# A two-block transformer kernel: delta-rule masks kept as half-wide blocks, sparse scores in pairs of 64 rows

**Profile.** How to read it: one execution, slowest core, us unless ns; L and a number is a source line. 1 busy time by engine, 2 the same in 40 slices (tenths; PEclk the granted TensorE clock), 3 DMA queues, 4 the chain that set the end, 5 groups by cost and what they waited for, 6 DMA issues and landing times.

```text
span 2231.3 us, 33504 instructions
## 1 busy us (share of the span) xinstructions
PE 2118.4 (95%) x12487; PEld 1747.1 (78%) x12487; DVE 1397.3 (63%) x2225; ACT 1076.6 (48%) x1871; POOL 280.6 (13%) x411
## 2 busy tenths in 40 slices
PE   7999899999999999899999999989989889999997
PEld 6887678888887888788888888867768877677673
DVE  6767446777778646554433456648847767656664
ACT  5565535666666534542322343744333344445552
POOL 1001001211111000000000000781411110011101
PEclk9999999999999999999999999999999989999999
DMA  5322433222223513143323142131010033479995
GB/s 196 119 67 27 103 103 90 78 62 81 64 64 138 170 57 114 55 135 106 101 93 97 57 152 101 38 123 64 32 48 2 3 106 122 191 267 415 416 399 189
DMA packets 163935, 270.25 MB, mean 121 GB/s; under 512 B 10889, under 2 KB 135129, under 8 KB 153945
## 3 DMA queue, kind: packets, MB, share of 16 engines
q1 hardware_dynamic: 159481, 252.70, 33.5%
q0 software_dynamic: 4320, 15.73, 1.9%
HBM read 236.95 MB, written 31.46 MB: 120 GB/s over the span
## 4 chain that ended last, share of the span: by engine, by line
PE 78%; DVE 8%; ACT 6%; DVEq 3%; issue 2%; DMA 1%; POOL 1%; POOLq 1%; ACTq 0%; SPq 0%
PE ps L185 19%; PE ps L187 19%; PE ps L186 19%; PE ps L4010 3%; DVE arena L3032 1%; PE ps L1787 1%; PE ps L1809 1%; PE ps L1251 1%; ACT pair L411 1%; PE ps L3974 1%; PE ps L3958 1%; ACT pair L1855 1%; DVE ring L3551 1%; PE ps L1226 1%; DVEq L3031 1%
## 5 line engine op out<-in xcount | busy, mean ns | idle before, releaser
L187 PE MATMUL ps<-pair,pair 128*128 128x512 f32 (+4 forms) x2024 | 753.7, 372 | 0.0
L185 PE MATMUL ps<-pair,pair 128*128 128x512 f32 (+4 forms) x1768 | 681.2, 385 | 13.2 <-DVE pair L437 6.2
L186 PE MATMUL ps<-pair,pair 128*128 128x512 f32 (+4 forms) x1768 | 680.4, 385 | 0.0
L187 PEld LDWEIGHTS ps<-pair,pair 128*128 128x128 f32 x2024 | 383.0, 189 | 66.0
L185 PEld LDWEIGHTS ps<-pair,pair 128*128 128x128 f32 x1768 | 335.4, 190 | 77.5 <-issue 24.7
L186 PEld LDWEIGHTS ps<-pair,pair 128*128 128x128 f32 x1768 | 335.1, 190 | 65.9 <-issue 6.9
L411 ACT ACTIVATE pair<-ring 128x2048 fp32r<-128x2048 f32 (+3 forms) x101 | 190.6, 1887 | 186.2 <-PE ps L187 165.7
L419 DVE TENSOR_TENSOR pair<-ring,pair 128x2048 fp32r<-128x2048 f32 (+3 forms) x94 | 213.6, 2273 | 105.8 <-ACT pair L411 105.6
L2021 DVE SCALAR_TENSOR_TENSOR arena<-arena 128x512 f32<-128x512 f32 x128 | 98.0, 765 | 21.5 <-issue 12.1
L185 PE MATMUL ps<-pair,ring_rounded 128*128 128x512 f32 x256 | 102.0, 398 | 3.3 <-DVE ring_rounded L2009 2.3
L185 PE MATMUL ps<-part,pair 128*128 128x512 f32 x256 | 101.0, 395 | 0.5 <-POOLq L174 0.5
(11 more groups left out here) (575 smaller groups left out, 3648.1 us busy)
## 6 DMA issues: line engine op xcount, KB each, us to landing
ring<-in_w_in SPq DMA_DIRECT2D x47, 1024.0 KB, 6.6
arena<-in_w_exp_down SPq DMA_DIRECT2D x23, 1024.0 KB, 10.9
ring<-in_w_up SPq DMA_DIRECT2D x16, 1024.0 KB, 5.4
ring<-in_w_down SPq DMA_DIRECT2D x16, 1024.0 KB, 5.1
ring<-in_w_exp_gate SPq DMA_DIRECT2D x16, 1024.0 KB, 8.9
ring<-in_w_exp_up SPq DMA_DIRECT2D x16, 1024.0 KB, 11.1
expert_results<-arena SPq DMA_DIRECT2D x22, 512.0 KB, 11.6
ring<-in_w_in SPq DMA_DIRECT2D x18, 512.0 KB, 4.5
```

What stands on the lines that cost most here:

```text
L185: nc.tensor.matmul(out, lhs[1], rhs[0], start=start, stop=False)
L186: nc.tensor.matmul(out, lhs[0], rhs[1], start=False, stop=False)
L187: return nc.tensor.matmul(out, lhs[0], rhs[0], start=False, stop=stop)
```

**Starting point.**

| what | us |
|---|---|
| median of 3 runs (lowest, highest) | 2239.88 (2236.45, 2240.92) |
| the profiled execution: its time | 2233.07 |
| its span | 2231.3 |
| TensorE matmul busy | 2118.4 (95%) |
| VectorE busy | 1397.3 (63%) |
| ScalarE busy | 1076.6 (48%) |
| GpSimd busy | 280.6 (13%) |
| first block's attention, 60 to 260 us: TensorE busy | 189.06 of 200.00 |
| sparse stage, 1510 to 1650 us: TensorE busy | 134.96 of 140.00 |
| delta stage, 1650 to 1830 us: TensorE busy | 155.22 of 180.00 |

**Reference program.**

```python
def gated_delta_rule(q, k, v, g, beta):          # chunks of 64, 8 heads of 64
    G = jnp.cumsum(gc, axis=-1)
    decay = jnp.exp(jnp.where(incl, G[..., :, None] - G[..., None, :], -jnp.inf))
    kk = jnp.einsum("bhnid,bhnjd->bhnij", kc, kc)
    a_mat = jnp.where(strict, bc[..., :, None] * kk * decay, 0.0) + jnp.eye(CHUNK_2, dtype=jnp.float32)
    rhs = jnp.concatenate([vc * bc[..., None], kc * (bc * jnp.exp(G))[..., None]], axis=-1)
    sol = lax.linalg.triangular_solve(a_mat, rhs, left_side=True, lower=True, unit_diagonal=True)
    ...
    def step(state, xs):
        u_n, w_n, q_n, qk_n, k_n, gl_n = xs
        v_new = u_n - jnp.einsum("bhck,bhkv->bhcv", w_n, state)
        o_n = jnp.einsum("bhck,bhkv->bhcv", q_n, state) + jnp.einsum("bhij,bhjv->bhiv", qk_n, v_new)
        state = state * gl_n[..., None, None] + jnp.einsum("bhck,bhcv->bhkv", k_n, v_new)
        return state, o_n

def dsa_attention(q, k, v, qi, ki, wi):          # 8 heads, 2 key heads, 8 index heads, top 128 keys
    ...
        rel = jax.nn.relu(jnp.einsum("bthd,bsd->bths", qi_b.astype(jnp.float32), kif))
        score = jnp.einsum("bth,bths->bts", wi_b.astype(jnp.float32), rel)
        score = jnp.where(key_pos < limit, score, -jnp.inf)
        _, sel = lax.top_k(score, topk)
        ...
        logits = jnp.einsum("btkgd,btjkd->btkgj", qg, ks).astype(jnp.float32) * (d ** -0.5)
        p = jax.nn.softmax(logits, axis=-1).astype(v.dtype)
        o = jnp.einsum("btkgj,btjkd->btkgd", p, vs)
```

**Change tried.** In the delta stage ScalarE copies the turned couplings out of PSUM as three 64-row pieces instead of one full tile: the two diagonal blocks side by side in a tile of 64 columns per head, and the off-diagonal block apart. The masks of levels 1 to 5 multiply this half-wide tile; the last level takes the off-diagonal block unmasked, and its mask product goes. The start of the turned inverse becomes one 128-row product in place of two of 64 rows. In the sparse stage the keys are kept unpadded, two heads to a tile, and every pair of heads is scored by two 64-row matmuls on the lower and upper row halves into two PSUM banks; ScalarE rectifies a pair at once. Of the last set of rows to be rotated, GpSimd keeps two tiles and VectorE takes the other two at the end of its steps; the steps before it are reordered. In the first block's attention the turn of the spread denominators comes one step later. In the diff, context lines and the declarations are cut.

```diff
@@ -1214,7 +1214,7 @@
 
-                return (u - 13) // 8 if u >= 13 and (u - 13) % 8 == 0 else None
+                return (u - 14) // 8 if u >= 14 and (u - 14) % 8 == 0 else None
@@ -2609,8 +2609,8 @@
-            CONV = (TRIG,) + tuple(range(2, 17)) + (SOFT, 17, SUMS) + tuple(range(18, 27))
-            CONV_COSTS = [0.5] + [3] * 12 + [1] * 3 + [4, 1, 2] + [1] * 4 + [3] + [1.5] * 4
+            CONV = (TRIG,) + tuple(range(2, 17)) + (SOFT,) + tuple(range(17, 25)) + (SUMS, 25, 26, 27, 28)
+            CONV_COSTS = [0.5] + [3] * 12 + [1] * 3 + [4] + [1] * 5 + [3] + [1.5] * 2 + [2] + [1.5] * 2 + [2] * 2
@@ -2648,7 +2648,14 @@
-                if 23 <= n:
+                if n in (27, 28):
+                    t = n - 25
+                    if t == 2:
+                        dve.wait_ge(s_trig, 1)
+                        dve.wait_ge(s_turned, 12)
+                    dve.wait_ge(core.unit_stored["act"], rows0 + 2 * NT + t + 1)
+                    index_rows_rotated(dve, t, tmp_dve)
@@ -2762,7 +2769,13 @@
+            tmp_dve = cv[:, 0:2, 0:6 * 32]
             assert core.top <= core.weights_at
+
+            def index_rows_rotated(eng, t, tmp):
+                h = heads_of(t, RI + 3, RIK + 1)
+                rotate(eng, h[:, :, 0:32], h[:, :, 32:64], t, 6, tmp[:, 0], tmp[:, 1])
+                eng.tensor_copy(heads_of(t, RIK + 1, RIK + 2), heads_of(t, RIK, RIK + 1))
 
@@ -2771,7 +2784,7 @@
-                    for t in range(NT):
+                    for t in range(NT if slot < 2 else 2):
@@ -2781,8 +2794,7 @@
-                            rotated(t, heads_of(t, RI + 3, RIK + 1), 6)
-                            gp.tensor_copy(heads_of(t, RIK + 1, RIK + 2), heads_of(t, RIK, RIK + 1))
+                            index_rows_rotated(gp, t, tmp)
             second["pool"] = rot_pool
@@ -2799,8 +2811,7 @@
-            core.top += T
-            relu = core.take(3, T)
+            relu = core.take(4, T)
             o = qF.rearrange("p c (t n) -> p t c n", t=NT)
@@ -2816,8 +2827,8 @@
-                at_once = max(1, NT // (t + 1))
-                batches += [(t, range(h, h + at_once)) for h in range(0, BH, at_once)]
+                at_once = 2 * max(1, NT // (t + 1))
+                batches += [(t, range(h + odd, h + at_once, 2)) for h in range(0, BH, at_once) for odd in range(2)]
@@ -2825,8 +2836,8 @@
-                table += [("score", t, h) for h in range(IH)]
-                cost += [0.3] * IH
+                table += [("score", t, pair) for pair in range(IH // 2)]
+                cost += [0.6] * (IH // 2)
@@ -2856,11 +2867,6 @@
-            def pad_pool(gp):
-                gp.memset(ikF, 0.0)
-                gp.memset(kF, 0.0)
-                gp.drain().then_inc(s_padded, 1)
-
@@ -2881,13 +2887,18 @@
-                    if b:
-                        pe.wait_ge(scores_read, U0 + max(1, b - 1))
-                    pe.wait_ge(i_relu, scored)
-                    for i, h in enumerate(hs):
-                        mm = nc.tensor.matmul(bank_of(b)[:, i * n:(i + 1) * n], qF[:, h // 2, t * P:(t + 1) * P],
-                                              kF[:, h // 4, h % 2, 0:n], start=True, stop=True)
-                    mm.then_inc(scores_ready, 1)
+                    if b % 2 == 0:
+                        if b:
+                            pe.wait_ge(scores_read, U0 + b)
+                        pe.wait_ge(i_relu, scored)
+                        for i, even in enumerate(hs):
+                            for odd in range(2):
+                                half = slice(64 * odd, 64 * odd + 64)
+                                mm = nc.tensor.matmul(bank_of(b + odd)[:, i * n:(i + 1) * n],
+                                                      qF[half, even // 2, t * P:(t + 1) * P], kF[half, even // 4, 0:n],
+                                                      start=True, stop=True)
+                                if even == hs[-1]:
+                                    mm.then_inc(scores_ready, 1)
@@ -2904,7 +2915,7 @@
-                    dve.wait_ge(scores_ready, U0 + b + 1)
+                    dve.wait_ge(scores_ready, U0 + b // 2 * 2 + 2)
@@ -2962,11 +2973,16 @@
-                    done = min(NB, probs_before(step))
-                    if done:
-                        pe.wait_ge(scores_read, U0 + done)
-                    nc.tensor.matmul(ps[:, 4 + n % 2, 0:(t + 1) * P], iqF[:, h // 2, t * P:(t + 1) * P],
-                                     ikF[:, h % 2, 0:(t + 1) * P], start=True, stop=True).then_inc(i_scored, 1)
+                    begun = probs_before(step)
+                    if begun:
+                        pe.wait_ge(scores_read, U0 + min(NB, begun + begun % 2))
+                    if begun > 2:
+                        pe.wait_ge(turned_copied, U0 + begun - 2)
+                    for odd in range(2):
+                        half = slice(64 * odd, 64 * odd + 64)
+                        mm = nc.tensor.matmul(ps[:, 4 + 2 * (n % 2) + odd, 0:(t + 1) * P], iqF[half, h, t * P:(t + 1) * P],
+                                              ikF[half, 0:(t + 1) * P], start=True, stop=True)
+                    mm.then_inc(i_scored, 1)
@@ -2980,24 +2996,18 @@
-                    if n == 0:
-                        act.wait_ge(s_padded, 1)
                     c, src = FS[n], ps[:, 4 + n % 4, :]
-                    if c in (4, 5, 10):
-                        dst = ikF if c == 10 else kF[:, c - 4]
-                        act.activation(dst[0:64, 0, :], src[0:64, :], ACT.Copy)
-                        ins = act.activation(dst[64:128, 1, :], src[64:128, :], ACT.Copy)
-                    else:
-                        ins = act.activation(qF[:, c, :] if c < 4 else iqF[:, c - 6, :], src, ACT.Copy)
-                    ins.then_inc(s_copied2, 1)
+                    dst = qF[:, c, :] if c < 4 else kF[:, c - 4, :] if c < 6 else iqF[:, c - 6, :] if c < 10 else ikF
+                    act.activation(dst, src, ACT.Copy).then_inc(s_copied2, 1)
                 if kind == "score":
                     t, n = n, index_of[n, h]
                     act.wait_ge(i_scored, n + 1)
-                    if n >= 3:
-                        act.wait_ge(i_used, n - 2)
+                    if n >= 2:
+                        act.wait_ge(i_used, n - 1)
                     else:
                         act.wait_ge(s_fturned, len(FS))
-                    act.activation(relu[:, n % 3, 0:(t + 1) * P], ps[:, 4 + n % 2, 0:(t + 1) * P], ACT.Relu)\
+                    two = slice(2 * (n % 2), 2 * (n % 2) + 2)
+                    act.activation(relu[:, two, 0:(t + 1) * P], ps[:, 4:8, :][:, two, 0:(t + 1) * P], ACT.Relu)\
@@ -3014,13 +3024,16 @@
-                    if h == 0:
-                        dve.tensor_scalar(sc, relu[:, n % 3, 0:k], iw[:, t, 0:1], None, ALU.mult).then_inc(i_used, 1)
-                    else:
-                        dve.drain()
-                        dve.scalar_tensor_tensor(out=sc, in0=relu[:, n % 3, 0:k], scalar=iw[:, t, h:h + 1], in1=sc,
-                                                 op0=ALU.mult, op1=ALU.add).then_inc(i_used, 1)
-                    if h == IH - 1:
+                    for odd in range(2):
+                        rectified, weight = relu[:, 2 * (n % 2) + odd, 0:k], iw[:, t, 2 * h + odd:2 * h + odd + 1]
+                        if h == 0 and not odd:
+                            ins = dve.tensor_scalar(sc, rectified, weight, None, ALU.mult)
+                        else:
+                            dve.drain()
+                            ins = dve.scalar_tensor_tensor(out=sc, in0=rectified, scalar=weight, in1=sc,
+                                                           op0=ALU.mult, op1=ALU.add)
+                    ins.then_inc(i_used, 1)
+                    if h == IH // 2 - 1:
@@ -3191,6 +3203,11 @@
+            side_by_side = lambda t: t.rearrange("p r k -> p (r k)")[:, 0:B4 * 64].rearrange("p (r k) -> p r k", r=B4)
+            NTD = [[side_by_side(NTr[par][h]) for h in range(2)] for par in range(2)]
+            NTX = [[NTr[par][h].rearrange("p r k -> p (r k)")[:, B4 * 64:B4 * P].rearrange("p (r k) -> p r k", r=B4)
+                    for h in range(2)] for par in range(2)]
+            NLD = [side_by_side(NL[h]) for h in range(2)]
             XD = [[X[par][h].rearrange("p r k -> p (r k)")[:, 0:B4 * 64].rearrange("p (r k) -> p r k", r=B4)
@@ -3301,7 +3319,10 @@
-                    pe.wait_ge(lmasked, level_count(c, l, h))
+                    if l < LAST:
+                        pe.wait_ge(lmasked, turn_count(c, l, h))
+                    else:
+                        pe.wait_ge(nt_copied, 2 * c + h + 1)
@@ -3311,10 +3332,10 @@
-                                mm = nc.tensor.matmul(blocks(level_bank(h, 0))[half, r, :], NL[h][half, r, half],
+                                mm = nc.tensor.matmul(blocks(level_bank(h, 0))[half, r, :], NLD[h][half, r, :],
```

(38 more changed lines are left out.)

**Predicted.** TensorE's wait on VectorE's masks was the delta stage's place to win; TensorE's own time counted in the sparse stage. Terms -10 + 1 - 7 - 2 - 1 = -19 us took 2239.9 to 2221 us, range 2206 to 2237.

**After the run.** The edit saved 1.2% of the run time.

The changed kernel takes 2210.27 us (2206.64 to 2212.83, 4 runs) against 2240.4 us: the ratio is 0.9878, with a 95% interval of 0.9855 to 0.9900. That is 27.3 us less by the ratio (0.0122 x 2240.4). These parts add up to 24.2 us: code that did not change took 3.6 us more in the traced execution of the changed kernel, nearly all of it between the first attention and the entry (992.29 us before, 996.12 after).

The account below looks back on a forecast made before the run.

Parts of the forecast that it names:

- the small terms: Outside the delta and sparse stages: 2 us for the entry's index rotation and 1 us for the first attention's moved turn.
- 10 us of shorter VectorE chain: Delta stage: last level's mask disappears and earlier masks shorten, cutting TensorE's 8.8 us wait on VectorE; 10 us credited.
- 1 us of copies: Delta stage: one ScalarE copy cut into three; only the first block's is exposed, costing some 1 us.
- TensorE's idle time, 24.78 us of a 180-us stretch: Delta stage: TensorE busy 155.22 of 180.00 us, so at most 24.78 us can be won without touching its work.
- The masks' width: Delta stage: forty half-wide masks at 418 ns replace 48 at 931 ns, so VectorE sheds about 26 us.
- The score pairs: Sparse stage: paired 64-row score matmuls may overlap, worth up to half of about 43 us; VectorE's selection limits credit to 7 us.
- The slower case: Pairs do not overlap, shared banks stall TensorE, rotation delays weight splits, small delta gain: near 2246 us; chance of slower 0.07.

**Why the prediction was right, and where its steps missed.**

The forecast was 2221 us within 2206 to 2237, faster; measured are 2210.27 us, 27.3 less by the ratio where 19 were forecast. The direction held, and the delta stage was rightly put first and the sparse stage second. The total was a third too small. Four steps missed, and that the time still lay well inside the range is in part luck: the delta stage and the small terms gave more than they were credited with (13.7 us against 9, 6.4 against 3), the sparse stage less (4.1 against 7).

**The main cause: VectorE's masks ahead of the delta stage's last level, and the clock that their wait cost.** The forecast gave the delta stage 10 us of shorter VectorE chain less 1 us of copies. The stage became 13.7 us shorter, and with its changes alone the kernel took 2221.89 us, ratio 0.9925 (0.9901 to 0.9949). Removing only the masks of the last level, eight products of 48, gave ratio 0.9925 as well (0.9899 to 0.9952) and a stage 11.0 us shorter. The reading that the wait of the last level's first matmul is the place to win was right. What was missing is the second half of its price. TensorE's timeline of the third block before (start, us, instruction, idle before it and what ended it):

```profile
1781.08 0.47 PE L3317 MATMUL ps<-ring 64*64 64x64 f32 x5 [2.54 <-DVE ring L3573]
...
1782.53 1.96 PE L3300 MATMUL ps<-arena,ring 128*128 128x128 f32 x8
```

TensorE stood still for 2.54 us. The first matmuls behind the wait took their usual time; from 1782.5 us on the granted clock was 0.50, the lower of the two levels (1.2 GHz), for 14 us, and eight matmuls of 128 columns took 1.96 us. The same place after the change:

```profile
1766.93 0.47 PE L3338 MATMUL ps<-ring 64*64 64x64 f32 x5 [1.33 <-DVE ring L3596]
...
1768.38 1.09 PE L3318 MATMUL ps<-arena,ring 128*128 128x128 f32 x8
```

The wait is 1.33 us, the clock stays at its upper level (2.4 GHz), and the same group takes 1.09 us. But the length of the wait does not decide it alone. In the second block of the changed kernel the clock fell behind the same 1.33 us, and in the kernel with the sparse stage's changes alone, whose delta stage is that of before, it stayed up behind 2.54 us in the third block:

```profile
1728.66 0.47 PE L3338 MATMUL ps<-ring 64*64 64x64 f32 x5 [1.33 <-DVE ring L3596]
...
1730.31 1.97 PE L3318 MATMUL ps<-arena,ring 128*128 128x128 f32 x8
```

```profile
1788.92 0.47 PE L3317 MATMUL ps<-ring 64*64 64x64 f32 x5 [2.54 <-DVE ring L3573]
...
1790.38 1.09 PE L3300 MATMUL ps<-arena,ring 128*128 128x128 f32 x8
```

What the change moves is how often the clock falls. The table has, for the trace of each kernel, this wait in the first three blocks and how often the clock fell during it or within 1.5 us of its end; and, for all runs, the mean granted clock, and the mean of time x clock, an estimate of the time at a full clock:

| kernel | wait, us | falls | clock (runs) | time x clock, us |
|---|---|---|---|---|
| before | 2.54 | 3 of 3 | 0.984 (24) | 2203.4 |
| four matmuls of no use put into the wait | 0.53 to 0.61 | 0 of 3 | 0.988 (12) | 2205.6 |
| no masks at the last level | 1.33 | 1 of 3 | 0.989 (4) | 2200.1 |
| the delta stage's changes alone | 1.33 | 0 of 3 | 0.989 (5) | 2198.4 |
| the sparse stage's changes alone | 2.54 | 2 of 3 | 0.982 (12) | 2195.9 |
| the whole change | 1.33 | 1 of 3 | 0.987 (4) | 2181.8 |

With the wait filled and no VectorE work removed the kernel took 2229.09 us, ratio 0.9963 (0.9944 to 0.9982), though its time at a full clock did not fall. So the clock is a cause by itself. In the two traces it makes up about half of the stage's gain, 6.7 of 13.7 us. Over the runs it makes up more: with the delta stage's changes alone the kernel gained 17 us, of which 5 remain at a full clock. The estimate is somewhat high, as in the 24 runs of before the time rose by 2.0 us for each 0.001 of clock lost, and it has 2.2. The forecast had no term for the clock. It also took TensorE's idle time, 24.78 us of a 180-us stretch, as the most that could be won without touching its work; in fact TensorE's busy time fell by 6.3 us (153.24 to 146.92) for the same number of recorded instructions.

**The masks' width was oversized.** The forecast let VectorE shed 26 us at 418 ns for a half-wide product; it shed 17.6 us (42.9 to 25.3). It let the whole 931 ns of a mask shrink with the width, and part of it does not. VectorE's timeline in the second block before (start, us, instructions), a pair of masks during which GpSimd worked too (its products ran from 1731.20 to 1735.46 us) and a pair alone:

```profile
1731.58 2.98 DVE L3551 TENSOR_TENSOR ring<-ring,arena 128x512 f32<-128x512 f32 x2
...
1739.13 1.29 DVE L3551 TENSOR_TENSOR ring<-ring,arena 128x512 f32<-128x512 f32 x2
```

After, a pair alone and the pair beside GpSimd:

```profile
1717.33 0.76 DVE L3572 TENSOR_TENSOR ring<-ring,arena 128x256 f32<-128x256 f32 x2
...
1720.82 2.47 DVE L3572 TENSOR_TENSOR ring<-ring,arena 128x256 f32<-128x256 f32 x2
```

GpSimd's timeline in that stretch after, with the instructions that overlap it:

```profile
1720.44 1.36 POOL L3158 TENSOR_TENSOR arena<-arena 128x512 f32<-128x512 f32 x1 [13.62 <-PE ps L3335]
1721.96 1.04 POOL L3262 TENSOR_TENSOR arena<-arena 128x512 f32<-128x512 f32 x1 [0.16 <-issue]
```

The pair alone goes from 1.29 to 0.76 us, the pair beside GpSimd from 2.98 to 2.47. Each product loses about 0.26 us, with GpSimd beside it or not; the 1.7 us by which the disturbed pair is longer (2.98 - 1.29, 2.47 - 0.76) stay. Forty times 0.26 us, and 7.1 us for the eight products that went (without them the forty wide ones took 35.8), make the 17.6 us. The Trainium skill says in "SBUF — State Buffer", section Summary: rules for kernel authors, that of a VectorE instruction with two SBUF inputs and a GpSimd one reading SBUF the second to issue is blocked until the first is done. The stretched pair agrees with that, at 2.47 us for 0.76 us of work; no run has the masks without GpSimd. On the path the width counts for little. At a full clock the third block took 38.57 us with the old code, 37.37 without the last masks, and 36.84 with the half width too: 1.20 us for the pair that went, 0.53 us for the half width of the rest.

**The score pairs were right in mechanism and oversized in worth.** The forecast said that pairs of 64 rows would overlap, take up to half of TensorE's time, and that VectorE's selection rounds would then come to the fore: 7 us. The pairs do overlap (8.6 to 4.5 us for the widest), but the stage gave 4.1 us, and with these changes alone the ratio was 0.9986 (0.9970 to 1.0003). By the chain of waits the stretch from the first selection to the first use of the last tile took 98.4 us before (1515.76 to 1614.19) and 99.3 us after (1512.14 to 1611.40). TensorE's busy time in it fell from 96.13 to 91.52 us without making it shorter, and VectorE's stayed at 86.0: VectorE's rounds make up most of this chain, and nothing of the saved time shows (97.7 us with the sparse changes alone). The gain is 1.8 us ahead of the stretch and 3.1 us behind it. The first attention up to its last pair, the entry and the sparse stage, first in the kernel before and then in the kernel after (start and end, length, busy time of PE, PEld, DVE, ACT and POOL, granted clock, DMA share and GB/s):

```profile
113.13:224.87 111.74, 107.14 (x735) 89.53 (x736) 76.44 (x192) 65.54 (x169) 5.69 (x5) 1.00 0.23 48
1330.30:1499.33 169.03, 159.65 (x764) 134.85 (x765) 104.12 (x154) 85.38 (x135) 83.81 (x131) 0.98 0.24 80
1499.33:1651.14 151.81, 142.76 (x722) 111.13 (x721) 110.13 (x241) 66.47 (x145) 41.41 (x54) 1.00 0.13 46
```

```profile
113.86:221.22 107.36, 105.56 (x734) 89.31 (x736) 76.18 (x192) 65.36 (x169) 5.69 (x5) 1.00 0.23 49
1331.58:1497.49 165.91, 159.70 (x764) 134.92 (x765) 109.46 (x168) 86.17 (x135) 72.63 (x115) 0.98 0.26 87
1497.49:1645.23 147.74, 134.94 (x723) 101.12 (x721) 111.31 (x241) 61.97 (x128) 41.34 (x54) 0.98 0.12 42
```

In the last row TensorE's busy time falls by 7.8 us and its granted clock from 1.00 to 0.98, some 3 us of 147.74. The old code lost clock in this stage too: it took 155.54 and 156.13 us at 0.97 in the traces of two kernels with the sparse code of before. But both traces with paired scores have a fall that none of the four with the old code has, behind a wait of TensorE on VectorE that the old code does not have there:

```profile
1593.01 1.26 PE L2883 MATMUL ps<-arena 128*128 128x64 f32 x6 [1.80 <-DVE arena L2935]
```

With the sparse changes alone the same wait is 1.80 us too, and over the runs of that kernel the clock was 0.982 where it was 0.984 before, while the time at a full clock was 7.4 us less. So by this estimate, which takes TensorE as the bound wherever the clock is low, the pairs saved about the 7 us that the forecast gave them, and some 4 of these went to the clock; the two stage times alone do not show it.

**The small terms were undersized.** The moved turn of the first attention was put at 1 us. TensorE had waited there for VectorE's spread of the denominators, as the waits of before show (us in total, times, longest):

```profile
PE ps L1261 <- DVE arena L1298: 3.2, 6, 0.8
```

After the change this wait is gone, and the attention's steps up to its last pair take 107.36 us instead of 111.74; about 1 us is lost again in what follows, which leaves 3.3. The entry was put at 2 us, by TensorE's wait of 1.2 us on GpSimd's rotation and two copies that go, and gave 3.1. That wait is gone, but more came from the new order of the steps: a wait of 3.9 us of the sums of the decays on VectorE is gone too, and TensorE's waits on ScalarE grew from 3.8 to 5.7 us. Neither part was run alone, so their shares rest on the two traces and on those of four kernels that lack these changes: there the attention took 111.7 to 111.8 us, and the entry 169.0 to 170.6.

**The slower case did not come.** It supposed that pairs would not overlap, that shared banks would make TensorE wait, and that the rotation on VectorE would delay the weight splits. The second came true: ahead of the attention's score pairs TensorE waits 5.3 us for the readers of these banks (3.5 for the rectified scores, 1.8 for VectorE's reads), where before it waited for none. The pairs overlapped all the same, and the entry became shorter.

Open is what decides whether the clock falls at a given wait: it falls in some executions of the same code and not in others, as the four blocks of the unchanged delta stage beside the new sparse stage showed (0.87 in two, 1.00 in two). The 1 us put on the copy cut in three was not measured by itself.

**What to carry to other kernels.**

A short wait of TensorE on another engine can cost twice: its own length, and the half-speed matmuls behind it. So look at the granted clock behind each recurring wait of a few us before pricing it, in more than one execution, and take the instruction just ahead of that wait away first: eight of 48 mask products carried 11.0 of 15.1 us in the traces, and as much as all the changes of the stage by the run times. Time freed on TensorE, which followed VectorE through the middle of the sparse stage, came out here only at the two ends of that stage.

**What the runs showed of the hardware.**

Counted over six traces, the clock fell to 0.50 at 5 of 6 waits of 2.54 us in a stretch of otherwise dense matmuls, at 2 of 9 waits of 1.33 us at the same place, and at none of three that matmuls of no use had shortened to 0.53 to 0.61 us; with those the kernel's ratio was 0.9963. It came back after 3 to 4 us in five of these seven cases, and after 14 and 17 us in the two others. The same code was granted 0.87 in one execution's blocks and 0.97 and 0.96 in another's. Over 24 runs of one kernel the mean granted clock went from 0.981 to 0.988, and the time from 2245.49 to 2231.07 us with it. Halving the columns of a VectorE product saved about 0.26 us where it ran alone (1.29 to 0.76 us for two) and as much beside GpSimd, where the narrow product still took 1.2 us. Clock losses come in untouched stretches too: the unchanged sparse stage took 151.78 us in one kernel and 156.13 us in another.
